# A hybrid attention layer on eight cores: the order of each engine worked out by list scheduling, loads and the memory norm placed anew

**Profiler page.** How to read it: one execution, slowest core, us unless ns; L and a number is a source line. 1 busy time by engine, 2 the same in 40 slices (tenths; PEclk the granted TensorE clock), 3 DMA queues, 4 the chain that set the end, 5 groups by cost and what they waited for, 6 DMA issues and landing times.

```text
span 1061.2 us, 16460 instructions; the slowest of 8 cores (1053.4 to 1061.2 us)
## 1 busy us (share of the span) xinstructions
PE 968.4 (91%) x5648; PEld 481.9 (45%) x5752; DVE 427.5 (40%) x932; ACT 385.6 (36%) x717; POOL 168.8 (16%) x242
## 2 busy tenths in 40 slices
PE   3979899999898899879778899999999999999998
PEld 1534454545447674334333344444444444444443
DVE  3546656666664564535456511221123221221111
ACT  4446445555458792235667211111010111111000
POOL 1334423333340002201210000000021000000000
PEclk9989999999998999889999999999999999999999
DMA  9986213020039889000300044447368244449361
GB/s 247 241 181 131 47 32 51 11 50 11 11 99 195 259 215 215 1 0 1 70 11 1 1 80 79 80 77 110 73 120 156 62 71 73 76 78 149 69 140 60
DMA packets 65569, 96.43 MB, mean 91 GB/s; under 512 B 27600, under 2 KB 38736, under 8 KB 63312
## 3 DMA queue, kind: packets, MB, share of 16 engines
q0 software_dynamic: 28480, 50.96, 30.2%
q1 hardware_dynamic: 19968, 40.09, 12.1%
q10 hardware_dynamic: 17040, 4.33, 1.9%
HBM read 133.74 MB, written 12.58 MB: 138 GB/s over the span
## 4 chain that ended last, share of the span: by engine, by line
PE 67%; DVE 9%; DMA 9%; ACT 7%; issue 5%; POOL 1%; ACTq 1%; SPq 0%; DVEq 0%; POOLq 0%
PE psall L295 67%; ACT arena L308 7%; DVE arena L321 6%; DMA arena<-v_scr 3%; DMA v_scr<-arena 2%; DVE arena L324 2%; DMA arena<-w_in_t 2%; DMA arena<-memt 1%; POOL arena L311 1%; PE psall L298 1%; DVE arena L311 1%; SPq L336 0%; ACTq L201 0%; ACTq L336 0%; DVE arena L330 0%
## 5 line engine op out<-in xcount | busy, mean ns | idle before, releaser
L295 PE MATMUL psall<-arena 128*128 128x512 bf16 (+5 forms) x5328 | 954.6, 336 | 89.0 <-DVE arena L321 35.2
L295 PEld LDWEIGHTS psall<-arena 128*128 128x128 bf16 x5432 | 461.3, 100 | 563.9 <-issue 126.4
L308 ACT ACTIVATE arena<-psall 128x512 bf16<-128x512 f32 (+4 forms) x350 | 226.6, 669 | 367.5 <-PE psall L295 320.8
L311 POOL TENSOR_TENSOR arena<-arena 128x256 f32<-128x256 bf16 (+3 forms) x180 | 120.7, 684 | 365.4 <-DVE arena L321 195.0
L308 ACT ACTIVATE arena<-arena 128x1 f32<-128x1 f32 (+6 forms) x284 | 111.2, 414 | 149.6 <-DVE arena L324 60.6
L311 DVE TENSOR_TENSOR arena<-psall,arena 128x512 f32<-128x512 f32 (+1 forms) x128 | 86.7, 688 | 195.9 <-PE psall L295 161.2
L311 DVE TENSOR_TENSOR arena<-arena,psall 128x512 bf16<-128x512 f32 x88 | 60.5, 688 | 243.7 <-PE psall L295 223.7
L321 DVE SCALAR_TENSOR_TENSOR arena<-psall,arena 128x128 bf16<-128x128 f32 (+2 forms) x372 | 110.0, 357 | 49.2 <-ACT arena L308 44.2
L324 DVE TENSOR_REDUCE arena<-arena 128x4 f32<-128x512 bf16 x80 | 54.0, 682 | 80.0 <-ACT arena L308 79.7
L308 ACT ACTIVATE arena<-psall,arena 128x512 bf16<-128x512 f32 (+2 forms) x78 | 52.0, 667 | 33.7 <-PE psall L295 25.3
L339 POOL DMA_DIRECT2D arena<-w_gu_t x22 | 16.5, 750 | 281.4 <-PE psall L295 255.2
(11 more groups left out here) (14 smaller groups left out, 16.8 us busy)
## 6 DMA issues: line engine op xcount, KB each, us to landing
arena<-w_gu_t POOLq DMA_DIRECT2D x22, 1024.0 KB, 8.6
arena<-w_in_t SPq DMA_DIRECT2D x12, 1024.0 KB, 11.7
arena<-w_d_t POOLq DMA_DIRECT2D x8, 1408.0 KB, 16.2
arena<-xr SPq DMA_DIRECT2D x4, 2048.0 KB, 12.7
outT<-arena SPq DMA_DIRECT2D x32, 256.0 KB, 4.0
arena<-xt POOLq DMA_DIRECT2D x7, 1024.0 KB, 18.4
v_scr<-arena ACTq DMA_DIRECT2D x32, 128.0 KB, 3.3
arena<-v_scr SPq DMA_DIRECT2D x4, 1024.0 KB, 8.7
```

The lines of the kernel that those rows point to most:

```text
L295: P.op("pe", lambda e: e.matmul(out, lhsT=lhsT, rhs=rhs, start=start, stop=stop), r, w)
L308: P.op("act", lambda e: e.activation(out=out, in_=in_, func=func, **kw), r, w)
L311: P.op(eng, lambda e: e.tensor_tensor(out=out, in0=in0, in1=in1, op=op), r, w)
```

**Old kernel.**

| | us |
|---|---|
| time before, median of 3 runs | 1066.7 (1064.08 to 1185.42) |
| profiled execution, its own time | 1062.71 |
| its span, slowest of 8 cores | 1061.2 |
| TensorE busy in the span | 968.4 |
| VectorE busy | 427.5 |
| ScalarE busy | 385.6 |
| GpSimd busy | 168.8 |
| mean granted clock of TensorE, by core | 0.983 to 0.987 |

**Computes.**

```python
h = x                                    # (2, 8192, 1024) f32
h = h + parallel_mixer(rms_norm(h, mix_norm_g), ...)
h = h + memory_cross_attention(rms_norm(h, cross_norm_g), rms_norm(mem, mem_norm_g), ...)
h = h + swiglu_ffn(rms_norm(h, ffn_norm_g), w_gate_up, w_down)

def parallel_mixer(xn, ...):
    q, k, v, u = split(xn @ w_in)        # 3 groups x 4 query heads, 4 key/value heads of 128, u 512 wide
    q = rope_partial(rms_norm(q, q_norm_g), cos, sin) * 128 ** -0.5
    k = rope_partial(rms_norm(k, k_norm_g), cos, sin)
    # (window, dilation) = (128, 1), (512, 4), (2048, 16): causal attention over strided keys,
    # the three groups merged by their softmax denominators
    pooled = pool_mixer(u, pool_w, pool_scale)   # trailing means over 2, 4, 8, 16 tokens, then a map
    return concatenate([attn, pooled]) @ w_out

def memory_cross_attention(hn, mem_n, ...):      # 256 memory tokens, 4 heads
    q = rms_norm(hn @ w_cq) * 128 ** -0.5
    k, v = split(mem_n @ w_ckv)
    return softmax(q @ rms_norm(k).T) @ v @ w_co

def swiglu_ffn(hn, w_gate_up, w_down):           # D_FF = 2816
    g, u = split(hn @ w_gate_up)
    return (silu(g) * u) @ w_down
```

**Change tried.** A method `order` takes the recorded operations and their dependences, gives each a modelled duration, and places them one by one: of the operations whose predecessors are placed, the one that can start earliest by the model, and among equals the one recorded first. An operation may lie at most 160 recorded places ahead of the first unplaced one, a DMA at most 40. The order found is fixed when the program is built. Reads of a PSUM bank no longer count as writes, but wait for reads of it by other engines. The first loads ask for single token tiles that wait for earlier ones, and chunks 3 and 4 of the weights are asked for later. The first four tiles compute their keys before their values, and of tiles 16 to 19 the queries come after values and keys. There are 8 value staging buffers instead of 4 in the halo, and 8 sets of small statistics. The memory tokens go to another address and are loaded after the second head, and their norm is woven into the first block of the output projection; the weights of cross-attention and several feed-forward tiles change addresses.

```diff
 class Prog:
     ENGS = ("pe", "act", "dve", "pool", "sp")
+    WINDOW = 160
+    DMA_WINDOW = 40
...
         for k in psr:
-            w = self.last_w.get(k)
-            if w is not None and not (w.eng == eng and k in w.psr):
-                deps[id(w)] = w
             for rd in self.readers.get(k, ()):
-                deps[id(rd)] = rd
-        for k in writes:
+                if rd.eng != eng:
+                    deps[id(rd)] = rd
+        for k in after + writes:
             w = self.last_w.get(k)
             if w is not None:
                 deps[id(w)] = w
             for rd in self.readers.get(k, ()):
                 deps[id(rd)] = rd
...
                 continue
+            o.pred.append(d)
+            d.succ.append(o)
             if d.eng == "pe" and eng == "pe" and not d.is_dma and not is_dma:
                 continue
             o.deps.append(d)
             d.needs_inc = True
-        self.streams[eng].append(o)
...
+    def order(self):
+        SEM, DMA_LAT, BW = 0.12, 2.2, 210e3
+        avail = {e: [] for e in self.ENGS}
+        free = {e: 0.0 for e in self.ENGS}
+        bus = 0.0
+        placed = [False] * len(self.ops)
+        head = 0
+        for o in self.ops:
+            o.left = len(o.pred)
+            if o.left == 0:
+                avail[o.eng].append(o)
+        nleft = len(self.ops)
+        while nleft:
+            best = None
+            for e in self.ENGS:
+                for o in avail[e]:
+                    if o.idx > head + (self.DMA_WINDOW if o.is_dma else self.WINDOW):
+                        continue
+                    t = max(free[e], o.ready)
+                    k = (t, o.idx)
+                    if best is None or k < best[0]:
+                        best = (k, o)
+            t, o = best[0][0], best[1]
+            e = o.eng
+            avail[e].remove(o)
             self.streams[e].append(o)
+            placed[o.idx] = True
+            nleft -= 1
+            while head < len(self.ops) and placed[head]:
+                head += 1
+            o.start = t
+            free[e] = t + o.cost
+            if o.is_dma:
+                bus = max(bus, free[e]) + o.nbytes / BW
+                o.end = bus + DMA_LAT
+            else:
+                o.end = free[e]
+            for s in o.succ:
+                r = o.end + (0.0 if s.eng == e and e == "pe" else SEM)
+                if r > s.ready:
+                    s.ready = r
+                s.left -= 1
+                if s.left == 0:
+                    avail[s.eng].append(s)
+        DBG["model"] = max(o.end for o in self.ops)
...
         def MM(out, lhsT, rhs, start, stop, r, w):
-            P.op("pe", lambda e: e.matmul(out, lhsT=lhsT, rhs=rhs, start=start, stop=stop), r, w)
+            P.op("pe", lambda e: e.matmul(out, lhsT=lhsT, rhs=rhs, start=start, stop=stop), r, w, max(0.056, 0.003 + size(out) / 2400))
...
         load_w(0, 1)
         load_x(1, 1)
         DMA("act", view(1 * KB, 256, F32), gain_d, (), ["gains0"])
-        load_x(2, 2)
-        load_w(1, 0)
-        load_w(1, 1)
-        load_x(4, 4, r=[("ws", 1)])
+        load_x(2, 1, r=[("x", 0)])
+        load_x(3, 1, r=[("x", 1)])
+        load_w(1, 0, r=[("ws", 0)])
+        load_w(1, 1, r=[("ws", 1)])
+        load_x(4, 4, r=[("x", 2)])
         MEMSET("dve", ones, 1.0, ["ones"])
...
-        load_w(3, 0)
-        load_w(3, 1)
...
+        seq = [("k", t) for t in range(4)] + [("v", t) for t in range(4)]
+        seq += [u for t in range(4, 16) for u in (("k", t), ("v", t))]
+        seq += [u for t in range(16, 20) for u in (("v", t), ("k", t))]
+        seq += [u for t in range(16, 20) for u in (("q0", t), ("q1", t))]
+        seq += [("q2", t) for t in range(16, 20)] + [("u", t) for t in range(15, 20)]
+        for t in range(20, 32):
+            seq += [("v", t), ("q0", t), ("q1", t), ("q2", t), ("kq", t)] + ([("u", t)] if t < 28 else [])
+        seq += [("u", t) for t in range(28, 32)]
+        chunk = {"k": 0, "kq": 0, "v": 1, "u": 2, "q0": 3, "q1": 4, "q2": 5}
+        both = ["dve", "act"]
+        mixed = ["act", "dve", "act", "pool"]
+        todo = {("v", 0): [lambda: scale_w(1, 0, both), lambda: scale_w(1, 1, both)],
+                ("k", 4): [lambda: load_x(8, 4)], ("k", 6): [lambda: load_x(12, 4)], ("k", 9): [lambda: load_x(16, 4)],
+                ("k", 5): [lambda: load_w(3, 0)], ("k", 7): [lambda: load_w(3, 1)],
+                ("k", 11): [lambda: load_w(4, 0), lambda: load_w(4, 1)],
+                ("k", 12): [lambda: scale_w(3, 0, mixed)], ("k", 13): [lambda: scale_w(3, 1, mixed)],
+                ("k", 14): [lambda: load_w(5, 0), lambda: load_w(5, 1), lambda: DMA("sp", psc, psc_d, (), ["psc"]),
+                            lambda: DMA("sp", pwf, pw_d, (), ["pwf"])],
+                ("k", 16): [lambda: scale_w(4, 0, both), lambda: scale_w(4, 1, both), lambda: load_w(2, 0), lambda: load_w(2, 1)],
+                ("v", 18): [lambda: scale_w(5, 0, mixed), lambda: scale_w(5, 1, mixed),
+                            lambda: TT("dve", poolw, pwf, psc, ALU.mult, ["pwf", "psc"], ["poolw"])],
+                ("q0", 16): [lambda: load_x(20, 4), lambda: WLOAD(view(2 * KB, 1024, BF16), bm_d[:, 0:1024], ["Bm"]),
+                             lambda: WLOAD(Bedge, bm_d[:, 1024:1152], ["Bedge"]),
+                             lambda: scale_w(2, 0, both), lambda: scale_w(2, 1, both)],
+                ("v", 20): [lambda: load_x(24, 4), lambda: WLOAD(mk16, mask_d[:, 0:256], ["mk16"]),
+                            lambda: WLOAD(mk4, mask_d[:, 256:1280], ["mk4"]),
+                            lambda: WLOAD(mk1_0, mask_d[:, 1280:2304], [("mk1", 0)])],
+                ("v", 24): [lambda: load_x(28, 4)]}
...
-        for T in range(32):
-            b = T // 4
-            if T in (1, 5, 9, 16, 20, 24):
-                load_x({1: 8, 5: 12, 9: 16, 16: 20, 20: 24, 24: 28}[T], 4)
-            gunit(T)
-            if T == 0:
-                scale_w(1, 0, ["dve", "act"])
-                scale_w(1, 1, ["dve", "act"])
-                load_w(4, 0)
-                load_w(4, 1)
-            if T < 16:
-                bk = unit(T, 0)
-                qk_norm(slot, bk, 0)
-                qk_pair(slot, T, [(bk, "k", 0)])
-                run_slot(slot)
-                slot += 1
-                bk = unit(T, 1)
+        seen = set()
+        held = {}
+        for kind, T in seq:
+            for f in todo.get((kind, T), ()):
+                f()
+            if T not in seen:
+                seen.add(T)
+                gunit(T)
+            bk = unit(T, chunk[kind])
+            if kind == "v":
                 v_post(slot, T, bk)
-                run_slot(slot)
-                slot += 1
-                if T in (4, 5):
-                    scale_w(3, T - 4, ["act", "dve", "act", "pool"])
-                    load_w(5, T - 4)
...
-        memf = view(156 * KB, 8 * 256, F32)
-        wckv = view(92 * KB, 8192, BF16)
-        wcq = view(164 * KB, 4096, BF16)
-        wco = view(172 * KB, 4096, BF16)
+        memf = view(60 * KB, 8 * 256, F32)
+        wckv = view(164 * KB, 8192, BF16)
+        wcq = view(92 * KB, 4096, BF16)
+        wco = view(100 * KB, 4096, BF16)
...
-                    load_h(h)
+                    if h != 2:
+                        load_h(h)
+                    if h == 1:
+                        DMA("sp", memf, mem_d, (), ["memf"] + over(slabkeys(1)))
                     if h == 2:
-                        WLOAD(wcq, w_cq_d, ["wcq"] + over(vkeys(0)))
-                        WLOAD(wco, w_co_d, ["wco"] + over(vkeys(0)))
-                    if h == 3:
-                        DMA("sp", memf, mem_d, (), ["memf"] + over(("pt", i) for i in range(4)))
                         for i in range(2):
                             WLOAD(wckv[:, i * 4096:(i + 1) * 4096], w_ckv_d[:, i * 4096:(i + 1) * 4096],
-                                  [("wckv", i)] + over(slabkeys(3)))
+                                  [("wckv", i)] + over(vkeys(0)))
+                    if h == 3:
+                        WLOAD(wcq, w_cq_d, ["wcq"] + over(slabkeys(3)))
+                        WLOAD(wco, w_co_d, ["wco"] + over(slabkeys(3)))
...
-        weave(O_units(0))
-        weave(O_units(1), (mem_norm_steps() + R_steps(0), 0.0, 0.85))
-        weave(O_units(2), (mem_kv_steps(), 0.0, 0.6), (R_steps(1), 0.0, 0.8), (Q_steps(0), 0.3, 1.0))
-        weave(O_units(3), (R_steps(2), 0.0, 0.8), (X_steps(0), 0.2, 1.0), (Q_steps(1), 0.1, 1.0))
+        weave(O_units(0), (mem_norm_steps(), 0.0, 0.8))
+        load_h(2)
+        weave(O_units(1), (R_steps(0), 0.0, 0.8), (mem_kv_steps(), 0.3, 1.0))
+        weave(O_units(2), (R_steps(1), 0.0, 0.8), (Q_steps(0), 0.1, 1.0))
+        weave(O_units(3), (R_steps(2), 0.0, 0.8), (X_steps(0), 0.1, 0.9), (Q_steps(1), 0.1, 1.0))
```

More of the change, by code:

```diff
@@ L21, with __init__ @@
 PI = float(np.pi)
+DBG = {}
 class Op:
-    __slots__ = ("eng", "emit", "deps", "needs_inc", "is_dma", "sem", "val", "prev_val", "psr")
```

(150 more changed lines are left out.)

59 lines of the change are left out of this document (7 added, 52 removed).

**After the run.** Faster: a run takes 4.5% less time than it did.

The changed kernel takes 1017.1 us (median of 4 runs, 1016.7 to 1020.9) against 1066.3 us before: a ratio of 0.9553, 95% interval 0.9521 to 0.9585. One of the four runs before, 1185.4 us, fell in a slower state of the chip and is left out of the ratio; without it the median before is 1065.9 us. The profiled execution took 1017.06 us, its span is 1015.5 us on the slowest core, and TensorE is busy for 957.7 us of it (before 968.4). The medians of the timed runs differ by 49.2 us, the two profiled executions by 1062.71 - 1017.06 = 45.7 us. Of the 45.7 us that also lie between the two spans, 10.7 us are less busy time and 35.0 us less idle time of TensorE.

What follows compares the result with a forecast made beforehand. TensorE was taken to bound the kernel, with idle time to win: 5 + 12 + 17 + 3 = 37 us, so 1066.7 - 37 = about 1030 us, range 1008 to 1058.

Steps and rivals of the forecast that it cites:

- 17 us for the waits between attention and the feed-forward part: From 424 to 636 us, 32 us of TensorE waits; memory norm off the path and look-ahead should win 17 us.
- The clock: 3 us forecast: From 424 to 477 us, granted clock of 0.87 came with gaps; fuller work should give back perhaps 3 us.
- 5 us for the first loads: At the start, early token tiles and first weight chunk no longer share the DMA with two early chunks: 5 us.
- The 12 us for projection and attention: From 27 to 371 us, other ready matmuls put into TensorE's waits should win about half, 12 us.
- The way to the other side: Wrong modelled durations block needed operations or delay weight loads; gains lost, feed-forward loads cost 0.8 us each: 1091 us; slower 0.07.
- no order can shorten a part already full: Feed-forward part: TensorE busy 105.47 us in a stretch of 106 us at full clock, so no gain from order.

**Why the prediction was right in its direction and range, and where its terms were off.**

**The main cause.** TensorE bounds the kernel, and the list scheduling fills the gaps in which it waited for VectorE and ScalarE. With the schedule alone on the old program the time was 1041.5 us, with the hand-made moves alone in recorded order 1066.3 us (ratio to before 1.0027, 0.9997 to 1.0057), and with both 1017.1 us. So nothing of the gain exists without the schedule; about half of it needs the moves as well. The larger half of the moves is that of the memory tokens. Before, their load was issued at 400.4 us, at the end of attention, and landed 13.9 us later; ScalarE was idle for 12.6 us and GpSimd for 15.7 us until it came. With the memory moves taken back and the schedule kept, the time was 1033.6 us, 16.5 us above the changed kernel, and TensorE waited 4.6 us for the norm of these tokens.

**The forecast of about 1030 us, 37 us less.** The time is 1017.1 us, 49.2 us less: inside the range of 1008 to 1058 us, and 13 us below the forecast. The mechanism named, idle time of TensorE filled by other ready work, is what the traces show: its idle time over the whole span fell from 92.8 to 57.8 us. The terms fit less well than the sum. On the two cores of the profile pages:

| us | forecast | measured |
|---|---|---|
| idle time up to the output projection (first loads 5, waits 12) | 17 | 5.8 |
| idle time from there to the feed-forward part | 17 | 29.3 |
| busy time, forecast as clock | 3 | 10.7 |
| sum | 37 | 45.7 |

The first row is 11 us too high and the other two are 20 us too low, so that the sum came out closer than its terms.

**The step that was off most by size: 17 us for the waits between attention and the feed-forward part.** The forecast had the schedule win about half of 32 us of waits. On the two cores of the profile pages the idle time of that part fell from 33.9 to 4.6 us, so nearly all of it, and the busy time by 5.1 us; by medians the part became shorter by 32.2 us, where 17 for waits and 3 for the clock had been forecast. Half was too cautious. A likely reason, argued and not tested by itself, is that output projection, query projection and cross-attention of neighbouring blocks hardly depend on each other, so that a ready matmul is mostly in reach. TensorE's order did most of this: with the moves in place it alone (with queries and memory keys recorded in single steps besides) shortened the part from 193.4 to 174.0 us, the order of the other engines alone to 188.0 us, both to 163.1 us.

**The clock: 3 us forecast.** Before, between 435 and 441 us TensorE was granted a clock of 0.51, about the lower level of 1.2 GHz, and 0.69 between 453 and 460 us. Waits of 2.31 and 3.35 us had ended at 435.94 and 456.40 us. These stretches of before (busy us of TensorE, clock, DMA share, GB/s):

```profile
435.00:441.00 6.00, 5.06 (x16) 0.51 0.00 0
...
453.00:460.00 7.00, 3.62 (x9) 0.69 0.00 1
```

And the same waits in TensorE's timeline (start, us, instructions, idle before):

```profile
435.94 5.28 PE L295 MATMUL psall<-arena 128*128 128x512 bf16 x16 [2.31 <-DVE arena L311]
...
456.40 3.57 PE L295 MATMUL psall<-arena 128*128 128x512 bf16 x8 [3.35 <-DVE arena L321]
```

So the forecast was right that the low clock came with the gaps. After, the whole middle part of that core runs at 1.00. Its busy time is 5.1 us smaller, and over the whole span TensorE's busy time fell from 968.4 to 957.7 us with the same matmuls, while the mean granted clock of the two cores rose from 0.983 to 0.992. How much of these 10.7 us is the clock is not separated. The Trainium skill, "TensorE: Matmul & The Clock Gate", section "A second HAM failure mode: psum-queue depth-cycling", tells of a kernel whose TensorE idles briefly and often between groups of matmuls, so that its clock swings between the two levels. The trace of before agrees in the swing between the levels, by the 0.51 and 0.69 above, but not in what went ahead of it: the clock fell at the two longest waits of the part, and 25 waits of 0.2 to 1.8 us between 466 and 593 us left it at 1.00 on this core (on one other core it fell once more, at 547 us).

**The step that failed outright: 5 us for the first loads.** The forecast took TensorE's 17.6 us of idle time in the first 27 us as the wait for the first weights and tokens, lengthened by two other early weight chunks, and expected the first ones sooner once these are asked for later. Only 13.1 us of the 17.6 are that wait:

```profile
PE psall L295 <- DMA arena<-xt: 13.1, 1, 13.1
```

After the change it is as long:

```profile
PE psall L306 <- DMA arena<-xt: 13.0, 1, 13.0
```

TensorE now does 7.39 us of work in the 27 us instead of 9.42. The two halves of the first weight chunk landed at 8.4 and 13.5 us before and at 8.7 and 13.8 us after, the first token tile at 13.0 and 12.9 us: holding back the later loads did not bring the first ones sooner.

The moves do help a little later, but the schedule gives that back. Up to 106 us TensorE is busy for 78.7 us before, 84.0 us with the moves in recorded order, 71.4 us with the schedule alone and 76.5 us with both. So the schedule costs the opening 7.5 us of work with the moves and 7.3 us without them. With TensorE alone reordered on the changed program it is busy for 85.8 us, with the other engines alone reordered for 80.7 us: the order of the others alone costs 3.3 us, and the rest appears only when both are reordered. The trace of the changed kernel shows for what TensorE waits there, beyond the 13.0 us for the first tile: 15.2 us for ScalarE, VectorE and GpSimd, against 2.2 us with the moves in recorded order, where token loads take 5.1 us more. In this stretch the DMA engines are busy for 0.86 of the time before and 0.77 after, and operations depend on when loads land, which the schedule knows only from its model. That the model's landing times are the fault is argued, not shown; no run changed them.

**The 12 us for projection and attention.** By medians the start of the output projection came 10.8 us earlier, where 5 + 12 had been forecast up to there. Behind the opening the filling is nearly complete: from 106 to 300 us TensorE is busy for 192.5 of 194 us, before 181.3 us. Here the forecast had the wrong engine. It expected other matmuls to be put into TensorE's gaps, but reordering TensorE alone gave 178.2 us against 174.5 us in recorded order, and reordering the others alone gave 188.0 us. On the profile pages TensorE's waits there for VectorE's fused multiplies were 11.5 us in recorded order, 12.5 us with TensorE alone reordered and 1.1 us with the others alone reordered. It was helped by their serving first what it needs next, more than by passing over the wait.

**The way to the other side, 1091 us by mismodelled durations and late weight loads, did not happen.** Between 742 and 848 us TensorE is busy for 105.47 us before and after. Of that rival only the opening's 7.5 us may be real. That no order can shorten a part already full held: the feed-forward part took 459.0 us instead of 461.2 us, and the 2.2 us are ten matmuls that now run before its first table load.

**What to carry to other kernels.**

Where one engine is the bound, divide the run at events rather than at fixed times, and add up that engine's idle time in each part. In this kernel the list schedule won nearly all of it in the part with much independent work in reach (29.3 of 33.9 us), not half, and lost 7.5 us of TensorE's work in the first 106 us. Reorder all engines, since here the order of the serving engines counted for the projection and TensorE's own for the cross-attention. Moves that measure as worth nothing under the old order can be worth some 24 us under the new one (1041.5 against 1017.1 us), so they have to be tried again with the schedule.

**What the runs showed that was not expected.**

Two parts of the change that measure 22.5 us and nothing by themselves give 49.2 us together. A schedule by modelled times can lose in the part that waits for DMA (7.5 us of TensorE's work by 106 us) while it wins elsewhere. And the matmuls behind a stall of TensorE can be slow as well: before, behind the wait of 2.31 us that ended at 435.94 us, matmuls with 512 columns started every 0.43 us at a granted clock of 0.50, against every 0.22 us at full clock.
